# A hybrid mLSTM and attention layer on eight cores: x blocks loaded at once, new tokens' stages in one piece, tile 0 in another order, and single weight chunks in the ring

## The chip, the cores and the metric

The kernel runs on the 8 cores of one Trainium2 chip (trn2). The metric is the device time in microseconds of the slowest core. The profile is that of one execution, on the slowest of its cores (core 1 here). Engines are named as in the profile: PE (TensorE), PEld (its weight loads), DVE (VectorE), ACT (ScalarE), POOL (GpSimd), SP (SyncE, which only issues DMAs here).

## What is computed

One layer of a streaming encoder trunk, on 16 prompts of 2048 frames and on 16 running streams of 16 new frames. The model width is 1024. An RMS norm, one combined input projection, an mLSTM branch (causal convolution of width 4 and SiLU on q and k) and a banded softmax attention branch (QK norm per head), gates, a merge, an output projection and a residual:

```
h = rms_norm(x, norm_g);  z = h @ w_in + b_in
mq, mk, mv, mo, mz, mi, mf, aq, ak, av, az, gm, ga = split(z)
q, k  = split(silu(causal_conv([mq, mk])))            # conv state kept per stream
h_m   = sigmoid(mo) * rms_norm(mlstm(q, k, mv, mi, mf))   # chunkwise, states C, n, m
h_a   = attend(rms_norm(aq), rms_norm(ak), av)            # own chunk + 8 chunks back, learned bias
u_m   = (h_m * silu(mz)) @ w_bm;  u_a = (h_a * silu(az)) @ w_ba
y     = x + (sigmoid(gm) * u_m + sigmoid(ga) * u_a) @ w_out
outputs: y, and for both sets of streams C, n, m, the last 3 conv rows, the last k and v rows
```

## The kernel before

**Tiles.** Each core has 2 prompts, cut into 8 tiles of 512 tokens (0 to 7; 3 and 7 end a prompt), and 2 x 16 new tokens (tile SM). The small tile's steps run beside those of tile 0, and its last projections beside tile 1. A tile's hidden state is kept transposed (`hT`, 128 x 8 x 512) so that weights and tokens meet on PE without further turning.

**Groups.** A tile's work on PE is 68 groups, each 8 matmuls of 128x512 that gather into one of three banks `pA` (gb uses two). `fm` groups (mq, mk, mo, mz, az, aq, ak, gm0, gm1, ga0, ga1; 4 each, L647) use one weight chunk, `tm` groups (mv, av; L659) and `go` groups (wout0, wout1; L851) read all four chunks of their piece, `gb` (wb0, wb1; L836) is the merge's projection. Between them stand light steps: xl/xa/xb (load an x block; sum of squares on ACT L895 and rsqrt on POOL L1446/L1449, scaling on DVE L1104; PE's transposes L629 and DVE's copy L1112), ft/fu/fv (convolution: ACT L940, L946, three taps on DVE L1182, tanh L985, product L1190; QK norm: squares L952, the sum on PE L667, Ln and Exp L990/L993, DVE L1198, L1237; z gates), gt/sc/gc (gates), ma to mh (mLSTM), as/am/ap/an/at (attention: scores L760, exp L1052, mask L1461 or L1309, values L776), co and ko (cached outputs through `stage`, L1245, L1252) and el/eb (bias).

**The order.** `plan()` puts everything in one list. `group_list()` gives the groups integer places; a light step gets a place between them by a table of numbers. Every engine walks the same list and does its own part of each step, in order; semaphores tie them. So a step that waits holds everything behind it on its engine, DMA issues on SP's and POOL's queues included.

**The ring.** Weights are 17 pieces of 4 chunks of 256 KB. The first use of a chunk loads it as float32 and casts it, on POOL's queue (`w_all`, L1375), into one of 12 places in `ring`, and SP writes it back to `wscr` (L1526); later tiles reload it from there on SP's queue (L1520). A load step `wl` stands in the list where its place is free. Chunks of fm and gb pieces go singly. mv, av, wout0 and wout1 are one load of four adjacent places, and wait for all four:

```
    for q, (g, c, n, t) in enumerate(loads):
        if w + n > NCHUNK:
            w = 0
        place.append(w)
        need.append(sorted({holder[x] for x in range(w, w + n) if holder[x] is not None}))
```

**The start.** SP loads the x blocks of tile 0 in turn into two buffers (`xin`, L1553), POOL issues the first eight chunks, then small constants and memsets (L1379 to L1390, with mixT and aqT, L1383 and L1384), then four chunks, then the rsqrts. The states of the new tokens come on ACT's queue (L863, L865).

## Time and profile before

| what | value |
|---|---|
| median of 3 runs | 1734.91 us (1730.11 to 1737.76) |
| the profiled execution | 1736.09 us |
| its span on core 1 | 1734.5 us (the eight cores: 1694.1 to 1734.5) |
| mean granted clock of PE on core 1 | 0.916 |
| busy: PE, DVE, ACT, POOL | 1367.6, 848.1, 812.4, 322.3 us |
| chain that ended last | PE 46%, DMA 15%, DVE 13%, issue 12%, ACT 9%, SPq 2% |

A busy PE is not a PE at full speed: the granted clock says which share of the time it ran at which of its levels of 1.2 and 2.4 GHz. In a row with brackets, the time in them is how long the engine stood idle before, and what ended it. Tile 0's first pass lies between 52 and 350 us, tile 1 up to 581, tiles 2 to 6 up to 1492, the last tile after that.

### The profile page before, as it was taken

What the parts mean: (1) busy time and instruction counts of PE and PEld (TensorE: products, weight loads), DVE (VectorE), ACT (ScalarE), POOL (GpSimd) and SP (SyncE); (2) the same over time, 40 slices, a digit from 0 to 9 for tenths busy, and PEclk for the clock granted to TensorE, in tenths of its full rate; (3) what the DMA queues carried; (4) which work ended last, traced back from release to release, by engine and by line L of the source; (5) the groups of instructions that cost most, each with busy time, mean ns of one, the idle gap of its engine ahead of it and who ended that gap; (6) DMA issues with size and microseconds to landing.
All of it is one profiled execution on the core that took longest, in us unless ns stands there. A gap on an engine that the chain in (4) does not pass through costs nothing.

```text
span 1734.5 us, 30017 instructions; the slowest of 8 cores (1694.1 to 1734.5 us)
## 1 busy us (share of the span) xinstructions
PE 1367.6 (79%) x8976; PEld 685.1 (39%) x8976; DVE 848.1 (49%) x1620; ACT 812.4 (47%) x1665; POOL 322.3 (19%) x509
## 2 busy tenths in 40 slices
PE   0557837797767899788986998799878987889857
PEld 0223314443433445444443444344434453434423
DVE  1453424653335744565456545663566455653422
ACT  1363524554433555455464545465545554455401
POOL 5110212113210112111221122112211131121211
PEclk9867968899988999899998999899989998999979
DMA  8375656337574255424725263526243634262274
GB/s 146 80 129 123 114 88 100 74 74 133 123 170 146 84 164 162 138 86 117 217 92 183 79 193 107 161 100 192 90 153 127 171 109 146 79 189 80 92 182 140
DMA packets 116727, 222.72 MB, mean 128 GB/s; under 512 B 24406, under 2 KB 29034, under 8 KB 111964
## 3 DMA queue, kind: packets, MB, share of 16 engines
q1 hardware_dynamic: 95076, 199.95, 39.7%
q0 software_dynamic: 18224, 20.20, 8.7%
q8 instruction: 79, 1.29, 0.3%
q10 hardware_dynamic: 3272, 0.65, 0.3%
...
## 4 chain that ended last, share of the span: by engine, by line
PE 46%; DMA 15%; DVE 13%; issue 12%; ACT 9%; SPq 2%; ACTq 1%; POOL 1%; DVEq 1%; POOLq 0%
PE ps_pA L647 22%; DMA wscr<-sb_ring 6%; PE ps_pA L659 5%; PE ps_pA L851 4%; DMA sb_ring<-wscr 4%; DVE sb_CA L1182 4%; PE ps_pA L836 4%; PE ps_pS L760 2%; PE ps_pXA L776 1%; ACT sb_CA L946 1%; DVE sb_aqT L1228 1%; SPq L1520 1%; DMA sb_ybuf<-x_p 1%; ACT sb_TH L985 1%; PE ps_pT L629 1%
## 5 line engine op out<-in xcount | busy, mean ns | idle before, releaser
L647 PE MATMUL ps_pA<-sb_hT,sb_ring 128*128 128x512 bf16 x2816 | 711.4, 400 | 13.4 <-DMA sb_ring<-wscr 5.2
L647 PEld LDWEIGHTS ps_pA<-sb_hT,sb_ring 128*128 128x128 bf16 x2816 | 272.2, 102 | 323.2 <-issue 78.3
L1052 ACT ACTIVATE sb_PT<-ps_pS 128x512 bf16<-128x512 f32 x280 | 167.5, 598 | 142.9 <-PE ps_pS L760 141.5
L851 PE MATMUL ps_pA<-sb_ring,sb_mixT 128*128 128x512 bf16 x512 | 134.7, 413 | 56.4 <-DMA sb_ring<-wscr 53.2
L978 ACT ACTIVATE sb_thg<-ps_pA,sb_bfm_h 128x512 bf16<-128x512 f32 x128 | 88.2, 689 | 172.3 <-PE ps_pA L647 131.8
L1182 DVE SCALAR_TENSOR_TENSOR sb_CA<-sb_zr,sb_cw,sb_CA 128x512 f32<-128x512 bf16 x192 | 146.0, 761 | 14.6 <-DVE sb_CA L1182 0.9
L760 PE MATMUL ps_pS<-sb_aqT,sb_KTr 128*128 128x128 bf16 x1120 | 112.2, 224 | 44.8 <-ACT sb_PT L1052 42.5
L1488 POOL TENSOR_TENSOR sb_mixT<-sb_scr 128x512 bf16<-128x512 f32 x64 | 90.1, 1408 | 300.6 <-DVE sb_scr L1350 280.2
L1350 DVE SCALAR_TENSOR_TENSOR sb_scr<-sb_thg,ps_pA 128x512 f32<-128x512 bf16 x128 | 85.4, 684 | 102.0 <-PE ps_pA L836 86.1
L659 PE MATMUL ps_pA<-sb_ring,sb_hT 128*128 128x512 bf16 x512 | 129.0, 398 | 6.5 <-DVE sb_QR L1198 4.3
L760 PEld LDWEIGHTS ps_pS<-sb_aqT,sb_KTr 128*128 128x128 bf16 x1120 | 79.4, 100 | 100.6 <-issue 73.5
L940 ACT ACTIVATE sb_zr<-ps_pA,sb_bfm 128x512 bf16<-128x512 f32 x64 | 44.2, 690 | 145.4 <-PE ps_pA L647 86.1
L1104 DVE TENSOR_SCALAR sb_xs<-sb_xin,sb_rsx 128x1024 bf16<-128x1024 f32 (+1 forms) x34 | 26.8, 789 | 157.2 <-POOL sb_rsx L1449 157.2
L1357 DVE SCALAR_TENSOR_TENSOR sb_ybuf<-ps_pA,sb_ybuf 128x512 f32<-128x512 f32 x68 | 46.7, 686 | 106.4 <-PE ps_pA L851 80.0
L851 PEld LDWEIGHTS ps_pA<-sb_ring,sb_mixT 128*128 128x128 bf16 x512 | 50.6, 104 | 114.1 <-issue 73.3
L964 ACT ACTIVATE sb_TH<-ps_pA,sb_bfm_h 128x512 bf16<-128x512 f32 x72 | 46.3, 643 | 102.7 <-PE ps_pA L647 99.7
L1454 POOL TENSOR_TENSOR sb_rho<-sb_wcol,sb_mhalf 128x4 f32<-128x4 f32 (+1 forms) x34 | 37.2, 1095 | 294.4 <-DVE sb_wcol L1275 294.3
L1198 DVE TENSOR_SCALAR sb_QR<-ps_pA,sb_bfm 128x512 bf16<-128x512 f32 (+1 forms) x72 | 49.8, 692 | 82.5 <-ACT sb_qsq L952 82.2
L1190 DVE SCALAR_TENSOR_TENSOR sb_qkT<-sb_TH,sb_CA 128x512 bf16<-128x512 bf16 x64 | 46.0, 719 | 77.7 <-ACT sb_TH L985 77.7
L629 PE MATMUL ps_pT<-sb_identb,sb_xs 128*128 128x128 bf16 (+1 forms) x272 | 22.2, 229 | 68.8 <-DVE sb_xs L1104 44.0
L776 PE MATMUL ps_pXA<-sb_Vr,sb_PT 128*128 128x65 bf16 x1120 | 46.1, 196 | 38.3 <-POOL sb_PT L1461 16.9
L659 PEld LDWEIGHTS ps_pA<-sb_ring,sb_hT 128*128 128x128 bf16 x512 | 49.5, 101 | 64.7 <-issue 18.4
...
## 6 DMA issues: line engine op xcount, KB each, us to landing
sb_ring<-wscr SPq DMA_DIRECT2D x364, 256.0 KB, 6.2
sb_ring<-wscr SPq DMA_DIRECT2D x28, 1024.0 KB, 5.9
...
sb_ybuf<-x_p SPq DMA_DIRECT2D x64, 256.0 KB, 3.9
y_p<-sb_ybuf SPq DMA_DIRECT2D x64, 256.0 KB, 2.5
sb_ring<-w_all POOLq DMA_DIRECT2D x52, 256.0 KB, 9.8
wscr<-sb_ring SPq DMA_DIRECT2D x52, 256.0 KB, 5.9
sb_ring<-w_all POOLq DMA_DIRECT2D x4, 1024.0 KB, 9.6
```

The costliest lines, as they stand in the source:

```text
L647: i = pe.matmul(pA[b][:, 0:NT], lhsT=wv[:, kc, :], rhs=hTv[p][:, kc, 0:NT], start=(kc == 0), stop=(kc == 7))
L659: pe.matmul(pA[b][0:n, :], lhsT=hTv[p][:, kc, c0:c0 + n], rhs=wv[:, kc, :], start=(kc == 0), stop=False)
L760: i = pe.matmul(pS[:, i4 * 128:(i4 + 1) * 128], lhsT=KTv[:, slot, h // 2, kt * 128:(kt + 1) * 128], rhs=aqv[sm][:, h, c0:c0 + 128], start= ...
L776: i = pe.matmul(pXA[:, o0:o0 + 65], lhsT=PTv(nk)[:, h, jj, :], rhs=Vv[:, slot, kt, h, :], start=(jj == 0), stop=(jj == nk - 1))
L836: i = pe.matmul(pA[b][:, 0:NT], lhsT=wbp[:, m, cc, :], rhs=src[:, cc, 0:NT], start=(cc == 0), stop=(cc == 3))
L851: i = pe.matmul(pA[b][0:n, :], lhsT=mixv[sm][:, dc, c0:c0 + n], rhs=wov[:, dc, :], start=(dc == 0), stop=(dc == 7))
L978: act.activation(out=thgv[sm][:, toff, 0:NT], in_=pb[:, 0:NT], func=AF.Tanh, bias=bfm_h[:, ch:ch + 1], scale=0.5).then_inc(*tick("a_thg", ...
L1052: act.activation(out=PT[:, nb * 512:(nb + 1) * 512], in_=pS[:, :], func=AF.Exp, scale=0.125) \
L1182: dve.scalar_tensor_tensor(out=acc, in0=z, scalar=cw[:, ch * 4 + jt:ch * 4 + jt + 1], in1=acc, op0=ALU.mult, op1=ALU.add).then_inc(*tick(" ...
L1198: dve.tensor_scalar(out=QR[qr][:, 0:NT], in0=pA[b][:, 0:NT], scalar1=bfm[:, ch:ch + 1], scalar2=None, op0=ALU.add).then_inc(*tick("d_qr", ...
L1350: dve.scalar_tensor_tensor(out=scrv[sm][:, m, 0:NT], in0=thgv[sm][:, 4 * m + d4, 0:NT], scalar=1.0, in1=pA[b][:, 0:NT], op0=ALU.add, op1=A ...
L1488: pool.tensor_tensor(out=mixv[sm][:, dc, 0:NT], in0=scrv[sm][:, 0, 0:NT], in1=scrv[sm][:, 1, 0:NT], op=ALU.add) \
```

## The change

1. **Start.** All four x blocks of tile 0 are loaded at once, into the two halves of `xin`, `scr` and `ybuf`; the step xa (squares, rsqrt) is split from a new step xc (scaling into two halves of `PT`), and tile 0's four xa stand before its first xc. POOL issues three chunks, waits for the third x block (`l_x2`) after its small constants, then issues nine. aqT's zeros are written by DVE, mixT's whole clearing is gone. st_C and st_n are loaded on SP's queue, after `d_xs` of block 3.
2. **Tile 0's order.** mq and mo in turn, mk and mz in turn; after ak and av come az with mq of tile 1 in turn, ga0 with mk of tile 1 in turn, then gm0.
3. **New tokens.** The convolution's taps, tanh and product of all eight channels are one set of operations each (through `scr`); QK norm has one sum, Ln and Exp for aq and one for ak; the z gates are formed once for mz and once for az; conv_s goes out for both streams together, k_s through `scr`.
4. **stage** is used in two halves (`st0`, `st1`) with their own semaphores.
5. **Ring.** Every load is one chunk, in any free place; a free list in order of release gives it. tm and go groups wait chunk by chunk.
6. **Distances.** LAG_AP 1.8 to 2.3; ft and fu of aq and ak later, those of mq and mk of tiles 0 and 1 as in the other tiles; attention starts 0.5 later (3 later in tile 0).
Some semaphores are merged.

The diff's core:

```diff
-LAG_AM, LAG_AP, LAG_AN, LAG_AT = 0, 1.8, 1, 2
+LAG_AM, LAG_AP, LAG_AN, LAG_AT = 0, 2.3, 1, 2
...
-    pair("mq", 0, None, 0)
-    pair("mk", 0, None, 0)
-    pair("mo", 0, None, 0)
-    pair("mz", 0, None, 0)
+    pair("mq", 0, "mo", 0)
+    pair("mk", 0, "mz", 0)
...
+        if i == 0:
+            pair("az", 0, "mq", 1)
+            pair("ga0", 0, "mk", 1)
+            pair("gm0", 0, None, 0)
+            continue
...
-            light += [(-3, s) for u, _ in x for s in u]
+            light += [(-3, (k, 0, j)) for k in ("xl", "xa") for j in range(4)] + [(-3, (k, 0, j)) for j in range(4) for k in ("xc", "xb")]
...
+    free, holder, place, need = list(range(NCHUNK)), {}, [], []
+    out = []
+    for s in [None] + raw:
+        if s is not None:
+            out.append(s)
+            for q in LN.get(s, ()):
+                if last_use[q] == s:
+                    free.append(place[q])
+        while free and len(place) < len(loads):
+            w = free.pop(0)
+            out.append(("wl", len(place)))
+            need.append(holder.get(w))
+            holder[w] = len(place)
+            place.append(w)
...
+        def xin_of(n):
+
+            return xinv[:, n % 2, :] if n not in (2, 3) else (scr[:, :], ybuf[:, 0:1024])[n - 2]
...
                     for dc in range(8):
-                        W.wait_ge(*at("o_mix", (t, dc)))
-                        i = pe.matmul(pA[b][0:n, :], lhsT=mixv[sm][:, dc, c0:c0 + n], rhs=wov[:, dc, :],
+                        q = LOADNO[s][dc // 2]
+                        W.wait_ge(*at(*arrival(q))); W.wait_ge(*at("o_mix", (t, dc)))
+                        i = pe.matmul(pA[b][0:n, :], lhsT=mixv[sm][:, dc, c0:c0 + n], rhs=v3(chunk(q), 2)[:, dc % 2, :],
...
+                    if sm:
+                        pe.matmul(pXA[:, 0:128], lhsT=blk64[:], rhs=qsqs[s[2]], start=True, stop=True).then_inc(*tick("p_ss", key))
...
+                elif kind == "ft" and s[2][0] == "m" and sm:
+                    W.wait_ge(*at("a_z", key)); W.wait_ge(*at("d_sz", 0)); W.wait_ge(*at("d_xs", (0, 2)))
+                    w4 = v3(cw[:], 8)
...
+                    dve.tensor_tensor(out=CAs, in0=zsv[:, :, :, 0:16], in1=tap(0), op=ALU.mult).then_inc(*tick("d_tap", (key, 0)))
+                    for jt in range(1, 4):
...
-                    dve.tensor_copy(out=stage[0:n, 0:512], in_=pT[0:n, 0:512]).then_inc(*tick("d_ko", key, ends=[("T", s)]))
+                    dve.tensor_copy(out=(scr if sm else stage)[0:n, h * 512:(h + 1) * 512], in_=pT[0:n, 0:512]) \
+                        .then_inc(*tick("d_ko", key, ends=[("T", s)]))
...
+                        elif q == 3:
+                            W.wait_ge(*at("l_x2", (0, 2)))
...
-                    if q == 7:
+                    if q == 2:
...
-                        pool.memset(mixT[:], 0.0)
-                        pool.memset(aqT[:], 0.0)
...
+                        W.wait_ge(*at("d_xs", (0, 3)))
+                        sp.dma_start(out=Cfs[g][:, :, 0:128], in_=st_C[g].rearrange("h k v -> k h v")).then_inc(*tick("l_sC", (g, "C"), 16))
```

Where the change moves instructions, three places.

POOL at the start, from the first weight chunks on (w_all) to the first x block's rsqrt (sb_rsx). Before, and then in the change:

```order
L1375 DMA sb_ring<-w_all 128x1024 x8
...
L1383 MEMSET sb_mixT 128x4096
L1384 MEMSET sb_aqT 128x4096
...
L1375 DMA sb_ring<-w_all 128x1024 x4
L1446 TENSOR_SCALAR sb_rsx<-sb_ssx 128x1
```

```order
L1444 DMA sb_ring<-w_all 128x1024 x3
L1447 DMA sb_wg<-w_g 128x288
...
L1454 MEMSET sb_mixT 128x8
L1455 MEMSET sb_mixT 128x16
L1444 DMA sb_ring<-w_all 128x1024 x9
L1511 TENSOR_SCALAR sb_rsx<-sb_ssx 128x1
```

The two whole memsets have left the line ahead of the rsqrts, and nine chunk issues stand behind the small ones where four stood.

ACT in the first groups of tile 0: sb_zr and sb_CA are one convolution's input and base, sb_CAs and sb_THs the new tokens', sb_GMT and sb_GMs the tanh of mo. Before, from one convolution to the next, and then in the change:

```order
L940 ACTIVATE sb_zr<-ps_pA,sb_bfm 128x512
L946 ACTIVATE sb_CA<-ps_pA,sb_cwb,sb_cw 128x512
L935 ACTIVATE sb_mixT<-ps_pA,sb_bfm 128x2x16
L944 ACTIVATE sb_convo<-ps_pA,sb_bfm 128x2x3
L946 ACTIVATE sb_CAs<-ps_pA,sb_cwb,sb_cw 128x32
L985 ACTIVATE sb_THs<-sb_CAs 128x32
L985 ACTIVATE sb_TH<-sb_CA 128x512
```

```order
L943 ACTIVATE sb_zr<-ps_pA,sb_bfm 128x512
L951 ACTIVATE sb_CA<-ps_pA,sb_cwb,sb_cw 128x512
L937 ACTIVATE sb_mixT<-ps_pA,sb_bfm 128x2x16
L947 ACTIVATE sb_convo<-ps_pA,sb_bfm 128x6
L996 ACTIVATE sb_TH<-sb_CA 128x512
L963 ACTIVATE sb_GMT<-ps_pA,sb_bfm_h 128x512
L963 ACTIVATE sb_GMs<-ps_pA,sb_bfm_h 128x32
```

The new tokens' base and tanh have left each channel, and the two operations of a group of mo stand between one convolution and the next.

SP in a middle tile, around the output projection: sb_ring<-wscr are the weight reloads, sb_ybuf<-x_p and y_p<-sb_ybuf the residual's load and the store of an output block. Before, and then in the change:

```order
L1505 DMA sb_ybuf<-x_p 128x512
L1595 DMA y_p<-sb_ybuf 128x512
L1520 DMA sb_ring<-wscr 128x4096
L1520 DMA sb_ring<-wscr 128x1024 x8
L1505 DMA sb_ybuf<-x_p 128x512
L1595 DMA y_p<-sb_ybuf 128x512
```

```order
L1582 DMA sb_ring<-wscr 128x1024 x10
L1570 DMA sb_ybuf<-x_p 128x512
L1668 DMA y_p<-sb_ybuf 128x512
L1582 DMA sb_ring<-wscr 128x1024
L1570 DMA sb_ybuf<-x_p 128x512
L1668 DMA y_p<-sb_ybuf 128x512
L1582 DMA sb_ring<-wscr 128x1024
```

The load of 4096 columns (wout1), which stood between the two halves of the output projection, is now single chunks that stand well ahead, and single reloads stand between the blocks of y.

## Rows read from the trace of the kernel before

**Rows 1.** Busy time by stretch (length; PE, PEld, DVE, ACT, POOL busy; clock, DMA share, GB/s)
```profile
0.00:52.24 52.24, 8.20 (x65) 7.17 (x65) 10.77 (x19) 8.18 (x13) 23.73 (x48) 1.00 0.78 151
52.24:154.37 102.13, 61.52 (x337) 28.02 (x335) 47.51 (x112) 48.82 (x125) 12.18 (x32) 0.74 0.54 99
154.37:228.08 73.71, 61.72 (x334) 25.57 (x333) 30.41 (x69) 35.80 (x90) 15.41 (x25) 0.87 0.63 110
228.08:350.00 121.92, 73.46 (x679) 42.81 (x676) 54.73 (x115) 48.40 (x108) 21.16 (x39) 0.80 0.50 89
...
581.30:767.30 186.00, 160.36 (x1067) 80.81 (x1066) 101.41 (x185) 98.65 (x197) 33.25 (x47) 0.95 0.43 131
```

**Rows 2.** Timeline of the start: start, length, engine, line, operation, [idle before <- what ended it]
```profile
14.24 3.50 POOL L1384 MEMSET sb_aqT<- 128x4096 bf16 x1
...
15.17 6.21 ACTq L865 DMA_DIRECT2D sb_ybuf<-st_n  x1
...
25.12 0.75 DVE L1104 TENSOR_SCALAR sb_xs<-sb_xin,sb_rsx 128x1024 bf16<-128x1024 f32 x1 [4.70 <-POOL sb_rsx L1449]
...
27.13 1.06 ACT L895 ACTIVATE sb_xs<-sb_xin 128x1024 bf16<-128x1024 f32 x1 [3.21 <-PE ps_pT L629]
...
29.45 0.76 DVE L1104 TENSOR_SCALAR sb_xs<-sb_xin,sb_rsx 128x1024 bf16<-128x1024 f32 x1 [1.08 <-POOL sb_rsx L1449]
...
43.35 3.58 PE L620 MATMUL ps_pXA<-sb_ident_f,sb_stage 6*128 6x6 f32 x16
...
47.23 0.73 DVE L1104 TENSOR_SCALAR sb_xs<-sb_xin,sb_rsx 16x1024 bf16<-16x1024 f32 x1
...
48.69 0.29 DVE L1112 TENSOR_TENSOR sb_hTs<-ps_pT,sb_gx 128x128 bf16<-128x128 bf16 x1 [0.72 <-PE ps_pT L629]
```

**Rows 3.** PE's waits, 52 to 154 us: for whom, us in total, times, longest
```profile
PE ps_pA L647 <- ACT sb_CA L946: 20.7, 7, 5.6
```

**Rows 4.** Groups by line, 52 to 350 us: DVE's taps of the small tokens
```profile
L1182 DVE SCALAR_TENSOR_TENSOR sb_CAs<-sb_mixT,sb_cw,sb_CAs 128x32 f32<-128x32 bf16 x24 | 6.0, 251 | 22.5 <-ACT sb_CAs L946 20.7 <-DVE sb_CAs L1182 0.3
```

**Rows 5.** PE's waits, 154 to 350 us
```profile
PE ps_pT L629 <- DVE sb_stage L1252: 20.5, 1, 20.5
...
PE ps_pXA L667 <- ACT sb_qsq L952: 9.2, 8, 1.9
```

**Rows 6.** The chain of work, 240 to 262 us: start, length, what
```profile
253.52 4.08 DMA k_s<-sb_stage
```

**Rows 7.** Timeline, two rows of tile 1
```profile
497.14 1.26 PE L776 MATMUL ps_pXA<-sb_Vr,sb_PT 128*128 128x65 bf16 x20 [13.70 <-POOL sb_PT L1461]
...
541.98 3.05 PE L647 MATMUL ps_pA<-sb_hT,sb_ring 128*128 128x512 bf16 x8 [3.52 <-DMA sb_ring<-wscr]
```

**Rows 8.** PE's groups by line, 581 to 1492 us (tiles 2 to 6)
```profile
L647 PE MATMUL ps_pA<-sb_hT,sb_ring 128*128 128x512 bf16 x1761 | 427.2, 389 | 2.4 <-DMA sb_ring<-wscr 1.7 <-ACT sb_QR L972 0.7
L851 PE MATMUL ps_pA<-sb_ring,sb_mixT 128*128 128x512 bf16 x320 | 85.0, 414 | 40.2 <-DMA sb_ring<-wscr 40.2
...
L776 PE MATMUL ps_pXA<-sb_Vr,sb_PT 128*128 128x65 bf16 x720 | 29.1, 195 | 12.1 <-DVE sb_PT L1309 10.2 <-DVE sb_ha L1327 1.3 <-issue 0.7
...
L667 PE MATMUL ps_pXA<-sb_qsq,sb_blk 128*128 128x512 bf16 x40 | 15.8, 396 | 13.1 <-ACT sb_qsq L952 12.9
```

**Rows 9.** DMA issues of the page: count, KB each, us from issue to landing
```profile
sb_ring<-wscr SPq DMA_DIRECT2D x364, 256.0 KB, 6.2
sb_ring<-wscr SPq DMA_DIRECT2D x28, 1024.0 KB, 5.9
...
sb_ring<-w_all POOLq DMA_DIRECT2D x52, 256.0 KB, 9.8
wscr<-sb_ring SPq DMA_DIRECT2D x52, 256.0 KB, 5.9
```

**Rows 10.** Timeline of the last tile: a group after a wait, and a dense stretch
```profile
1661.69 5.50 PE L851 MATMUL ps_pA<-sb_ring,sb_mixT 128*128 128x512 bf16 x16 [13.01 <-DMA sb_ring<-wscr]
...
1689.20 12.25 PE L647 MATMUL ps_pA<-sb_hT,sb_ring 128*128 128x512 bf16 x56 [0.18 <-DVE sb_scr L1350]
```

More of the change, by code:

```diff
@@ L267, in plan, with loads_of @@
-    LN = {s: load_no(s) for s in raw if s[0] in ("fm", "tm", "gb", "go")}
+        whole = name in TM or name[:4] == "wout"
+        for c in range(4) if whole else (s[3],):
+            if (s[1], name, c) not in load_of:
+                load_of[(s[1], name, c)] = len(loads)
+                loads.append((PIDX[name], c))
+    def loads_of(s):
+        t, name = 0 if s[1] == SM else s[1], piece_of(s)
+        return [load_of[(t, name, c)] for c in (range(4) if name in TM or name[:4] == "wout" else (s[3],))]
@@ L268, in plan @@
+    LN = {s: loads_of(s) for s in raw if s[0] in ("fm", "tm", "gb", "go")}
     last_use = {}
     for s in raw:
[L270 to L280 removed]
@@ L289, in plan @@
     first = {}
-    for k, (g, c, n, t) in enumerate(loads):
-        first.setdefault((g, c), k)
+    for k, piece in enumerate(loads):
+        first.setdefault(piece, k)
     bank, n = {}, 0
@@ L307, in numbered @@
 def numbered(test):
-    line = [s[1:] for s in ORDER if test(s)]
+    line = [s[1:] for s in ORDER if len(s) > 2 and test(s)]
     return {k: i for i, k in enumerate(line)}, line
@@ L324 @@
 for _s in ORDER:
-    if _s in LOADNO and FIRST[LOADS[LOADNO[_s]][0:2]] == LOADNO[_s] and LOADNO[_s] not in FIRST_USE.values():
-        FIRST_USE[_s] = LOADNO[_s]
+    for _q in LOADNO.get(_s, ()):
+        if FIRST[LOADS[_q]] == _q and not any(_q in v for v in FIRST_USE.values()):
+            FIRST_USE.setdefault(_s, []).append(_q)
 HT_END = {t: [s for s in ORDER if s[0] in ("fm", "tm") and s[1] == t][-1] for t in range(9)}
@@ L861, in scalar_program @@
                 act.dma_start(out=dst[:], in_=src).then_inc(*tick("l_const", dst.name, 16))
-            for j in range(2):
-                act.dma_start(out=Cfs[j][:, :, 0:128], in_=st_C[j].rearrange("h k v -> k h v")).then_inc(*tick("l_sC", (j, "C"), 16))
-                with nc.allow_non_contiguous_dma("one column"):
-                    act.dma_start(out=Cfs[j][:, :, 128:129], in_=st_n[j].rearrange("h (k o) -> k h o", o=1)) \
-                        .then_inc(*tick("l_sC", (j, "n"), 16))
             for C.pos, s in enumerate(ORDER):
@@ L1069, in vector_program @@
             W = Waits(dve)
+            dve.memset(aqT[:], 0.0)
+            dve.memset(aqs, 0.0).then_inc(*tick("d_set", "zeros"))
             W.wait_ge(*C.total("l_const"))
@@ L1184, in vector_program @@
                 elif kind == "fu" and s[2][0] == "m":
[L1185 to L1190 removed]
+                    ch, th, ca = QCH[s[2]] + s[3], THN[key] % 2, ZN[key] % 3
```

464 lines of the change are left out of this document (246 added, 218 removed).

## Prediction

> **What bounds the kernel now.** I read the busy times by stretch first, with the stretches cut at the tiles. TensorE (PE) is the busiest engine in all of them, but the share differs [rows 1]. In a middle tile it works 160.4 of 186.0 us at a granted clock of 0.95; in the first 52.24 us it works 8.2; in the three stretches up to 350 us it works 61.5 of 102.1, 61.7 of 73.7 and 73.5 of 121.9 us, with the clock at 0.74 to 0.87. A clock between 1.2 and 2.4 GHz is a mixture of the two levels, so there PE pays twice: it stands, and works at half speed for part of what is left. The room is therefore in the start, in tile 0 and in the waits of the middle tiles, and I read each of these places in the view that names its last waiter: the timeline of the start, PE's waits from 52 to 350 us, PE's groups by line from 581 to 1492 us, and single rows of tiles 1 and 7.
>
> **Start.** Before, GpSimd (POOL) clears mixT and aqT, 3.50 us each, ahead of the rsqrt that the first x block waits for; DVE's first scaling starts at 25.12 [rows 2]. The blocks follow each other at 4.33 us (25.12 to 29.45), since square, rsqrt, scale, transposes and copy make one chain. x0's transposes take 3.58, and the last small block, scaled, transposed and copied, 1.75 (47.23 to 48.98). PE's first projection starts at 52.24. After: the memsets are gone from POOL (7.0 us earlier, 18.1), the four blocks are loaded at once, each into a buffer of its own, and their squares (1.06 each on ACT) leave the chain, so four blocks at 4.33 - 1.06 = 3.27, x0 and two small blocks make 13.1 + 3.6 + 3.5 = 20.2: 38.3. That is **-14**. If only one memset counts, because the first x block or the constants arrive later, it is -10.5; if x0 runs beside the blocks, -17.5. The state loads st_C and st_n, up to 6.21 us of issue each on ACT's queue, move to SP's, after the scaling of block 3. They delay the write-backs behind them there, and so the reuse of the chunks. The 12 chunks loaded first cover it: the next is used 12 groups of 3.5 us, 42 us, later, and takes 5.9 to write back its place's old chunk and 9.8 to land [rows 9]. Of four issues, 25 us at most, all but some 0 to 3 us fit; I take nothing.
>
> **First 16 groups of tile 0 (102.1 us).** PE stood 20.7 us before projections for ScalarE (ACT) to empty a bank (its row for the taps' base, L946) [rows 3]. In the old order mq and mk come alone: each group hands ACT three large operations and five small ones, and the small ones sit in the same line. The 24 small taps alone kept DVE 6.0 us busy and 22.5 idle, nearly all of it for ACT [rows 4]. The change puts mo between mq's groups and mz between mk's, so that ACT's and DVE's chain of one convolution lies under two groups of PE, and makes the small taps one set of 8 operations. What is left is the busiest engine. That is PE with 61.5 us at a clock of 0.74, 61.5 x 0.74 = 45 at full clock; ACT has 48.8 and DVE 47.5, each some 5 less with the small work in one piece. A clock that rises only in part adds about 10: I take 56, **-46**. Bounds: 45 (-57), and 75, where half of the idle time stays (-27).
>
> **Groups 17 to 32 (73.7 us).** PE waited 9.2 us in eight pieces before the sums of squares, four small ones for each of aq and ak beside the large ones [rows 5]; they become one matmul each, and fu comes later by 0.4 to 2 groups. With a little clock: 63, **-11** (bounds 0 and -15).
>
> **228 to 350 us.** The longest wait of the kernel is here: 20.5 us, PE's transposes for DVE's copy into stage [rows 5]. The copy waited for the store of the previous half, k_s, which was issued behind a write-back on SP's in-order queue and itself took 4.08 us [rows 6]. The change writes k_s from scr, in two halves, so no copy waits for a store here. aqT's zeros now come from DVE, and the merge of tile 0 waits for k_s to be out of scr, some 60 groups later: nothing. mq and mk of tile 1 now run in turn with az and ga0, not alone, which saves as in the first stretch, though less, since gm0 and the small attention are here too. 121.9 - 20.5 - 1 - 5 = 95, **-27**; bounds -15 (a third of the wait comes back as another wait for SP) and -35.
>
> **Tile 1.** One reload came 3.52 us late [rows 7]; the ring's free list issues it when any chunk is free: **-4**. The 13.70 us for a mask on POOL, which also issues the first loads of the weights, stay: nothing in the change takes them away.
>
> **Tiles 2 to 6.** In this stretch the output projection (of the tile before, tiles 1 to 5) waited 40.2 us in all for its weights, and no other projection waits to speak of: 2.4 for 1761 matmuls at L647 [rows 8]. The reason is the place in the ring. wout1 is one load of four adjacent chunks, issued when the last of the four is free; counted in the order before, that is 1 group before its first use, in the order after, where any free chunk will do, 11, 10, 9 and 8 groups for its four chunks. A tile has 68 groups in 186 us, 2.7 us each, so the lead becomes 22 to 30 us against a landing time of 6.2 [rows 9]. All of the 40.2 goes. After such a wait PE also works its first group at the half rate: in the last tile 16 matmuls took 5.50 us [rows 10], where at the rate of the dense stretch (56 in 12.25, 0.219 each) they take 3.5, so 2.0 more. Five times: 10. Together **-50**; bounds -25 (half of it is the next wait of the ring or of DVE) and -60. SP issues 84 more loads, on a queue that is not the bound (no chain of the profile names it above 2%, SPq). PE's added waits, one for each chunk, cost nothing where the chunk has landed. The single reloads now stand between the output blocks' loads and stores of y on SP's queue, and such a store waits for DVE; what they can lose there is one group, 2.7 us, out of 22 or more.
>
> Here the trace and a rule stand against each other. 256 KB land in 6.2 us and 1024 KB in 5.9 [rows 9], so four single loads cost nothing in latency if they are under way together; one after another they would be 24.8 us, 2.9 more than a lead of 8 groups. The Trainium skill ("DMA: Bandwidth & Descriptors", section on bandwidth) says to batch DMAs to at least 1 MiB, and its fit for one DMA on GpSimd's path, 2.0 us and the bytes over 436 GB/s (section on the anatomy of one DMA), gives by estimate 10.4 us for four singles and 4.4 for one piece. By that the 28 pieces would cost 28 x 6.0 = 168 us more wherever nothing covers them; the rows show no such growth with size.
>
> **Last tile.** The same wait, for wout1 of tile 6, stands alone at 1661.69, 13.0 us long, with the half rate behind it: **-15** (bounds -8, -17).
>
> The wider spacing of the steps (attention's lag, fu of the QK norm, tile 0's attention later) I cost at nothing: it moves light steps under other groups. If the cover fails, the price is a wait like those for PT, below.
>
> **Sum.** 14 + 46 + 11 + 27 + 4 + 50 + 15 = 167, against the profiled run of 1736.1 us (1.2 us above the median of the runs shown, 1734.9): **1569 us**. Its own range, from the bounds taken half at a time, is 1540 to 1605.
>
> **Rivals.**
> (b) Tile 0 gives half: the two conv stages are chains through ACT, DVE and ACT again, and turn into waits on DVE, or the clock stays low as it is there now (0.74 to 0.87). 84 becomes 42: 1611. For it: in that stretch ACT and DVE are already at 47% busy and in order; against it: in tiles 1 to 6 the same groups in turn run at 0.95.
> (c) More goes: the spacing takes the 12.9 us of waits for qsq and the 10.2 for PT in tiles 2 to 6 [rows 8] and the 13.7 in tile 1: 1569 - 37 = 1532. For it: it moves just those steps. Against: they wait for ACT, which gets no less to do.
> (d) Half of the waits for wout come back under another name, such as y's buffers or POOL's mix: 1569 + 33 = 1602.
> (e) Slower. The single loads of the four whole pieces (112 where there were 28) stand one by one on SP between y's stores, and each comes late. Exposed by 167 / 112 = 1.5 us each, the gain is gone; at the landing time less one group, 6.2 - 2.7 = 3.5, it is 392 us on top of the forecast: about 1960. Against it: 364 loads of this size, on this queue, cost L647 2.4 us in five tiles. If only the fourth of each piece is late by 2.9, it is 28 x 2.9 = 81: 1650. That is how the page's rule would show.
> (f) Nothing changes: the waits are only where DVE's or ACT's work would hold PE anyway. About 1736. Against: the waits named end with a DMA or a store, and ACT and DVE are busy for just over half of a middle tile.
>
> **Chances.** Forecast 0.49, (b) 0.22, (c) 0.14, (d) 0.08, (e) 0.04, (f) 0.03. The range leaves out (e), (f) and the ends of the others: 1525 to 1640; its upper end holds (b) and (d) together (1644) nearly. A measurement of this kernel tells 0.5%, some 8.7 us, from no change. Faster by more: 0.93; within it: 0.03; slower: 0.04.
>
> **What would show it.** Right: first projection near 38 us; group 17 about 95; the end of tile 0's first pass (350 before) near 250; no wait of PE for stage's copy; waits of L851's successor for its weights under 5 us in tiles 2 to 7, and tiles of about 176 us. Wrong: PE waiting for a single reload; tile 0's clock still under 0.8; a wait for DVE where the banks were; y's stores holding loads on SP.

## The result, and the profile after

The changed kernel takes 1644.62 us (median) beside 1736.34 of the kernel before; the ratio is 0.947, with a 95% interval of 0.942 to 0.952. Forecast were 1569, with a range up to 1640. The gain is real and a little over half of what was forecast: the profiled run went from a span of 1734.5 to one of 1636.4 us, 98.1 less, where the sum said 167. In some executions of any kernel here the cores of a die run at a lower clock and the time is longer; ratios and intervals leave these out, the medians in us do not.

The stretches of the kernel after, cut at the same places as [rows 1] (length; PE, PEld, DVE, ACT, POOL busy; clock, DMA share, GB/s). The third cut is taken at the first group of az, 225.88 before; the 228.08 of [rows 1] lies one group later:

```profile
0.00:39.89 39.89, 8.20 (x65) 7.17 (x65) 13.95 (x21) 8.06 (x13) 17.25 (x46) 1.00 0.95 183
39.89:112.12 72.23, 47.28 (x305) 23.48 (x303) 32.86 (x63) 43.89 (x107) 15.13 (x38) 0.82 0.98 142
112.12:200.37 88.25, 62.39 (x330) 25.40 (x329) 40.27 (x81) 33.42 (x77) 15.18 (x22) 0.83 0.60 105
200.37:329.70 129.33, 84.44 (x691) 48.60 (x690) 52.33 (x108) 51.94 (x112) 23.56 (x41) 0.78 0.47 83
329.70:547.22 217.52, 173.70 (x1238) 88.68 (x1235) 105.29 (x201) 100.64 (x206) 51.87 (x86) 0.91 0.61 140
547.22:723.72 176.50, 158.71 (x1060) 80.37 (x1059) 105.10 (x190) 98.51 (x197) 33.73 (x47) 0.96 0.53 142
```

| stretch | before, us | after, us | moved | forecast | moved, median of cores |
|---|---|---|---|---|---|
| start, to the first projection | 52.2 | 39.9 | -12.4 | -14 | -14.1 |
| groups 1 to 16 | 102.1 | 72.2 | -29.9 | -46 | -30.9 |
| groups 17 to 32 | 71.5 | 88.2 | +16.7 | -11 | +15.0 |
| az to tile 1's gates | 124.1 | 129.3 | +5.2 | -27 | -0.7 |
| tile 1 | 231.3 | 217.5 | -13.8 | -4 | -1.9 |
| tiles 2 to 6 | 911.2 | 859.6 | -51.6 | -50 | -47.7 |
| the last stretch | 242.0 | 229.6 | -12.4 | -15 | -11.4 |

The columns before and after are each the slowest core of one run (core 1, then core 4). The last column takes, for each stretch, the median over the six cores of each run whose records of PE are complete. It differs where one core is not like the others: in tile 1 core 1 took 231.3 us before, the other five 215 to 226.

So the start, the middle tiles and the end went about as said, and tile 0's first pass (the three stretches from group 1 to tile 1's gates) did not: 84 us forecast, 8 came. The 76 that are missing there are more than the whole gap of 69; tile 1, on these two cores, gave part of it back. PE's clock in tile 0 is still 0.78 to 0.83, and PE stands for 25 to 45 us of each stretch.

**Start.** The timeline after, to be read beside [rows 2]:

```profile
1.99 3.47 DVE L1089 MEMSET sb_aqT<- 128x4096 bf16 x1 [1.99 <-PEq L384]
...
17.75 0.57 POOL L1514 TENSOR_TENSOR sb_rsx<-sb_rsx,sb_mhalf 128x1 f32<-128x1 f32 x1
...
20.47 0.19 DVE L1092 TENSOR_SCALAR sb_bfm_h<-sb_bfm 128x44 f32<-128x44 f32 x1 [14.73 <-DMA sb_relc<-relb_c]
...
21.46 0.75 DVE L1127 TENSOR_SCALAR sb_PT<-sb_xin,sb_rsx 128x1024 bf16<-128x1024 f32 x1
...
24.62 0.75 DVE L1127 TENSOR_SCALAR sb_PT<-sb_xin,sb_rsx 128x1024 bf16<-128x1024 f32 x1
...
27.88 0.74 DVE L1127 TENSOR_SCALAR sb_PT<-sb_scr,sb_rsx 128x1024 bf16<-128x1024 f32 x1
```

DVE clears aqT before it has anything to do, the four rsqrts are one after another on POOL (the first power at 17.75), and the scalings follow at 3.16 and 3.26 us (3.27 said). The first scaling is at 21.46 instead of 18.1. That is not POOL's doing: its first power ends at 18.32, although POOL stood 3.75 us for the third x block and then issued nine chunks. DVE itself stands until 20.47 for the load of small constants (relb_c) and prepares them until 21.46; this is the late arrival of the constants that the prediction named as a bound of this step. The first projection is at 39.89 (38.3 said).

**Tile 0.** PE's waits after, from 39.9 to 112.1, from 112.1 to 200.4 and from 200.4 to 329.7 us (for whom, total, times, longest); the answers to [rows 3, 5]:

```profile
PE ps_pA L654 <- ACT sb_QR L976: 16.5, 3, 6.8
PE ps_pA L654 <- ACT sb_CA L951: 4.1, 3, 2.0
```

```profile
PE ps_pA L666 <- DVE sb_QR L1237: 9.3, 2, 5.0
PE ps_pXM L749 <- DVE sb_hm L1345: 6.6, 1, 6.6
```

```profile
PE ps_pXA L786 <- DVE sb_has L1392: 9.5, 2, 6.4
PE ps_pS L770 <- ACT sb_PT L1071: 8.1, 7, 2.1
PE ps_pT L833 <- DVE sb_KTr L1381: 5.6, 1, 5.6
```

The wait for stage (20.5) and the nine us before the sums of squares are gone, and so is most of the old wait for the taps' base. In their place stand waits for the z gates (QR) and for DVE's hm, has and KTr: many short waits, not one large stall. They name the last waiter only; what lies behind them is looked for on POOL, SP and DVE, below.

**Tiles 2 to 6.** PE's groups by line after, the answer to [rows 8]:

```profile
L654 PE MATMUL ps_pA<-sb_hT,sb_ring 128*128 128x512 bf16 x1762 | 425.2, 387 | 4.8 <-ACT sb_QR L979 4.5 <-DVE sb_ybuf L1424 0.4
L859 PE MATMUL ps_pA<-sb_ring,sb_mixT 128*128 128x512 bf16 x320 | 78.7, 390 | 0.0
...
L770 PE MATMUL ps_pS<-sb_aqT,sb_KTr 128*128 128x128 bf16 x720 | 69.6, 219 | 26.8 <-ACT sb_PT L1071 25.5
...
L786 PE MATMUL ps_pXA<-sb_Vr,sb_PT 128*128 128x65 bf16 x720 | 28.8, 194 | 0.0
L677 PE MATMUL ps_pXA<-sb_qsq,sb_blk 128*128 128x512 bf16 x40 | 15.7, 391 | 5.5 <-ACT sb_rstd L1009 5.5
```

The output projection (L859) waits for nothing any more, where 40.2 us stood. The squares fell from 13.1 to 5.5 and the values (L786) from 12.1 to 0, while the scores (L770) went from 22.1 to 26.8. The DMA issues of the page, the answer to [rows 9]:

```profile
sb_ring<-wscr SPq DMA_DIRECT2D x476, 256.0 KB, 4.3
sb_ring<-w_all POOLq DMA_DIRECT2D x68, 256.0 KB, 7.5
wscr<-sb_ring SPq DMA_DIRECT2D x68, 256.0 KB, 6.9
```

There are 476 reloads of 256 KB where there were 364 and 28 large ones, and their median from issue to landing is shorter (4.3 us, 6.2 before).

### The profile page after: what moved, and what is told of

Same layout as the page of the kernel before. It is cut to its first block, busy times and chain, and to the rows that moved or that the text cites. A ratio compares the mean times of both kernels' runs of the same rounds, so it can differ in the third digit from the quotient of the medians.

```text
span 1636.4 us, 30181 instructions; the slowest of 8 cores (1613.1 to 1636.4 us)
## 1 busy us (share of the span) xinstructions
PE 1340.9 (82%) x8954; PEld 680.7 (42%) x8954; DVE 859.8 (53%) x1580; ACT 808.3 (49%) x1640; POOL 330.3 (20%) x519
## 4 chain that ended last, share of the span: by engine, by line
PE 52%; DVE 12%; issue 11%; ACT 11%; DMA 9%; SPq 2%; POOL 1%; ACTq 1%; DVEq 1%; POOLq 0%
PE ps_pA L654 27%; DMA wscr<-sb_ring 6%; PE ps_pA L846 4%; DVE sb_CA L1220 4%; PE ps_pA L666 4%; PE ps_pA L859 3%; PE ps_pS L770 3%; DMA sb_ybuf<-x_p 2%; ACT sb_CA L951 1%; PE ps_pXA L786 1%; ACT sb_TH L996 1%; ACT sb_PT L1071 1%; PE ps_pA L644 1%; DVE sb_ybuf L1424 1%; DMA sb_relc<-relb_c 1%
## 5 line engine op out<-in xcount | busy, mean ns | idle before, releaser
L654 PEld LDWEIGHTS ps_pA<-sb_hT,sb_ring 128*128 128x128 bf16 x2816 | 267.8, 101 | 320.6 <-issue 78.3
L770 PE MATMUL ps_pS<-sb_aqT,sb_KTr 128*128 128x128 bf16 x1120 | 110.3, 222 | 66.8 <-ACT sb_PT L1071 64.5
L1553 POOL TENSOR_TENSOR sb_mixT<-sb_scr 128x512 bf16<-128x512 f32 x64 | 86.5, 1351 | 274.5 <-DVE sb_scr L1417 251.7
L770 PEld LDWEIGHTS ps_pS<-sb_aqT,sb_KTr 128*128 128x128 bf16 x1120 | 78.9, 99 | 123.2 <-issue 91.6
L859 PE MATMUL ps_pA<-sb_ring,sb_mixT 128*128 128x512 bf16 x512 | 125.8, 392 | 2.7 <-POOL sb_mixT L1553 2.4
L666 PE MATMUL ps_pA<-sb_ring,sb_hT 128*128 128x512 bf16 x512 | 124.4, 387 | 0.1
L957 ACT ACTIVATE sb_qsq<-ps_pA,sb_bfm 128x512 bf16<-128x512 f32 x64 | 44.0, 687 | 87.6 <-PE ps_pA L654 87.4
L1444 POOL DMA_DIRECT2D sb_ring<-w_all x68 | 38.0, 566 | 200.3 <-DMA wscr<-sb_ring 133.7
L859 PEld LDWEIGHTS ps_pA<-sb_ring,sb_mixT 128*128 128x128 bf16 x512 | 49.4, 101 | 56.1 <-issue 10.4
L1374 DVE TENSOR_TENSOR sb_PT<-sb_PT,sb_EBM 128x1024 bf16<-128x1024 bf16 (+1 forms) x64 | 49.6, 776 | 42.5 <-ACT sb_PT L1071 42.5
L1237 DVE TENSOR_SCALAR sb_QR<-ps_pA,sb_bfm 128x512 bf16<-128x512 f32 x64 | 47.6, 744 | 43.6 <-ACT sb_qsq L957 41.4
```

The source lines that it names most:

```text
L654: i = pe.matmul(pA[b][:, 0:NT], lhsT=wv[:, kc, :], rhs=hTv[p][:, kc, 0:NT], start=(kc == 0), stop=(kc == 7))
L666: pe.matmul(pA[b][0:n, :], lhsT=hTv[p][:, kc, c0:c0 + n], rhs=v3(chunk(q), 2)[:, kc % 2, :], start=(kc == 0), stop=False)
L770: i = pe.matmul(pS[:, i4 * 128:(i4 + 1) * 128], lhsT=KTv[:, slot, h // 2, kt * 128:(kt + 1) * 128], rhs=aqv[sm][:, h, c0:c0 + 128], start= ...
L859: i = pe.matmul(pA[b][0:n, :], lhsT=mixv[sm][:, dc, c0:c0 + n], rhs=v3(chunk(q), 2)[:, dc % 2, :], start=(dc == 0), stop=(dc == 7))
L1374: dve.tensor_tensor(out=PTv(nk)[:, hs, lo:hi, :], in0=PTv(nk)[:, hs, lo:hi, :], in1=EBMv[:, hs, e0:e0 + hi - lo, :], op=ALU.mult).then_inc ...
L1553: pool.tensor_tensor(out=mixv[sm][:, dc, 0:NT], in0=scrv[sm][:, 0, 0:NT], in1=scrv[sm][:, 1, 0:NT], op=ALU.add) \
```

## Experiments

Two views suggested the first theory. POOL's waits for a write-back, in the first 600 us, before and after (the lines are the kernels' own):

```profile
POOL sb_ring L1375 <- DMA wscr<-sb_ring: 48.4, 6, 19.3
```

```profile
POOL sb_ring L1444 <- DMA wscr<-sb_ring: 133.7, 17, 19.5
```

In tile 0's first pass alone, before (52.2 to 350 us) and after (39.9 to 329.7 us), they are:

```profile
POOL sb_ring L1375 <- DMA wscr<-sb_ring: 9.3, 3, 6.5
```

```profile
POOL sb_ring L1444 <- DMA wscr<-sb_ring: 101.0, 13, 16.2
```

In tile 1 they hardly changed: 39.0 before, 32.7 after. And the chain of the changed kernel near the end of groups 17 to 32 (start, length, what):

```profile
169.50 16.18 DMA wscr<-sb_ring
...
187.62 4.25 DMA wscr<-sb_ring
...
192.41 0.63 POOL sb_ring L1444
...
193.45 0.56 POOL sb_rsx L1514
194.01 1.01 POOL sb_rho L1519
195.11 0.42 DVE sb_hm L1345
...
195.67 0.70 PE ps_pXM L749 x4
```

A write-back landed 16.18 us after its issue. SP stood for it before a reload and issued the next write-backs behind that; POOL's next chunk load waited for one of these; the rsqrt and the power of the mLSTM's norm stood behind that load in POOL's line, and DVE and PE behind those. SP's waits from 30 to 350 us show what the write-backs stand behind: reloads that wait for PE to be done with a place (the largest sum, nearly all of it after 200 us), then bias loads, conv stores and state stores that wait for DVE:

```profile
SPq L378 <- PE ps_pA L654: 114.9, 19, 20.3
SPq L378 <- DVE sb_EBM L1111: 31.0, 2, 19.2
SPq L378 <- DVE sb_stage L1305: 30.2, 2, 24.5
...
SPq L378 <- DVE sb_mfin L1176: 20.5, 2, 20.0
```

Theories: (1) this line of write-backs; (2) the chain of ACT and DVE in tile 0, by the order of its groups or the distances of the steps; (3) the DMA engines, which are full from 39.9 to 112 us (share 0.98).

All ratios below are to the kernel before on the same chip, so that the changed kernel, 0.947, can be compared with each.

**Write-backs four groups early (e1).**

```diff
+GROUPS = [s for s in ORDER if s in LOADNO and s[1] != SM]
+AHEAD = {}
+for _i, _s in enumerate(GROUPS):
+    for _q in FIRST_USE.get(_s, ()):
+        AHEAD.setdefault(GROUPS[max(_i - 4, 0)], []).append(_q)
...
-                for q in FIRST_USE.get(s, ()):
+                for q in AHEAD.get(s, ()):
```

> The changed kernel, with SP issuing the write-back of each weight chunk four groups earlier in the list (bias loads, state stores and conv stores then stand behind more write-backs, not ahead of them). Theory 1 (in tile 0 the weight supply runs through two in-order queues: write-backs stand late on SP, POOL waits for them before the next first load, and rsx, zh, vu and rho of POOL stand behind that wait): POOL's waits for write-backs, 32.6 us from 39.9 to 112 and 40.4 from 112 to 200, fall to less than half, the stretch from the first projection to tile 1's gates (289.8 us) becomes 15 to 35 us shorter, the time about 1610 to 1630. Theory 2 (the chain ACT, DVE, ACT of the convolutions in turn with the gates) and theory 3 (the new tokens' cache loads fill the DMA engines): within 5 us of the changed kernel, 1644.

1607.43 us, 0.928 (0.924 to 0.932), 33 us below the changed kernel by the ratios. POOL's waits:

```profile
POOL sb_ring L1449 <- DMA wscr<-sb_ring: 5.8, 2, 4.3
```

133.7 us became 5.8. The gain lies in groups 17 to 32 (88.2 to 74.0) and in tile 1 (217.5 to 196.7). The first 16 groups did not move (72.2 to 75.9), and the stretch from az little (129.3 to 123.7; by the median of cores 125.7 to 123.8). Theory 1 holds for groups 17 to 32 and for tile 1. In tile 1 the kernel before had the same waits, so these 20 us are a gain beyond the forecast, not a part of what was missing. No run puts the early write-backs into the kernel before.

**Cache loads later (e2), and the same on e1 (e8).**

```diff
-    light += [(5, ("al", SM, 0, 0)), (5.1, ("al", SM, 0, 1))]
+    light += [(20, ("al", SM, 0, 0)), (20.1, ("al", SM, 0, 1))]
```

> The changed kernel, with the first loads of the new tokens' k and v caches at group 20 where they stand at group 5. Theory 3 (they fill the DMA engines, whose share is 0.98 from 39.9 to 112 us, and delay weights and write-backs): first 16 groups 72.2 to some 60 us, time 1620 to 1635. Theory 1: the write-backs land a little sooner, 0 to 8 us less. Theory 2: no change.

> The kernel with the early write-backs (e1) and the new tokens' cache loads at group 20 instead of group 5. In e1 the DMA engines are busy all the time in the first 16 groups (share 1.00). Theory 3 in this form (once the write-backs run early, the DMA engines are the bound there): the first 16 groups 75.9 to some 66 us, time 1595 to 1600. Rival (they are full because they have slack to fill, and no engine waits for them): within 4 us of 1607.

0.953 (0.949 to 0.958) and 0.936 (0.931 to 0.940): neither is faster than the kernel it was made from. In e2 the share of the DMA engines in the first 16 groups fell from 0.98 to 0.75, and the stretch took 72.2 us as before. Theory 3 falls in both forms.

**Attention's and the QK norm's distances as before (e4).** In tile 0 attention keeps its later start, and the QK norm gets the old distances of the other tiles (1.6 and 3.2), not tile 0's own (1.2 and 1.7; see e15).

```diff
-LAG_AM, LAG_AP, LAG_AN, LAG_AT = 0, 2.3, 1, 2
+LAG_AM, LAG_AP, LAG_AN, LAG_AT = 0, 1.8, 1, 2
...
-                    light += [(k + 1, ("fv", i, name, c4)), (k + 2.1, ("ft", i, name, c4)), (k + 3.6, ("fu", i, name, c4))]
+                    light += [(k + 1, ("fv", i, name, c4)), (k + 1.6, ("ft", i, name, c4)), (k + 3.2, ("fu", i, name, c4))]
```

> The changed kernel with the old distances in all tiles: attention's lag 1.8, ft and fu of aq and ak at 1.6 and 3.2 after the group, attention 0.5 earlier in tiles 1 to 7. The prediction costed the wider spacing at nothing: within 5 us of 1644. Rival (the spacing is what took the waits for PT from 42.5 us of the whole run to 64.5): 10 to 20 us faster, 1625 to 1635. Other rival (it took away the waits for the sums of squares in the middle tiles): 10 to 25 us slower.

0.945 (0.939 to 0.950): not told apart from the change. This part of the spacing is worth nothing that shows, as forecast.

**Gates earlier, on e1 (e5).**

```diff
-        g0 = at[("fm", i, "aq", 0)] - 0.5 if i else at[("fm", 0, "mk", 0)] - 0.5
+        g0 = at[("fm", i, "aq", 0)] - 0.5 if i else at[("fm", 0, "mq", 1)] - 0.5
...
-    g0 = at[("fm", 0, "mk", 0)] + 1.5
+    g0 = at[("fm", 0, "mq", 1)] + 1.5
```

> The kernel with the early write-backs (e1), and the input and forget gates of tile 0 and of the new tokens six groups earlier, beside mq and mo instead of mk and mz. With the write-backs early, the first 16 groups still take 75.9 us, nearly all of what is lost in the second eight, where gates, z gates, bias and convolution stand together on ACT and DVE. Theory (that crowd is the chain there): the first 16 groups take 60 to 66 us and the time falls by 8 to 14 us against e1, to about 1595. Rival (the chain is the convolution with mz itself: TH, QR and CA buffers in turn): within 4 us of e1's 1607.

0.933 (0.929 to 0.938): no gain; the first 16 groups took 74.7 us. Moving the gates does not help there.

**Tile 0's old order, alone (e3) and with the old distance on e1 (e6).** The old order with all else as in the change (e3) has no time: in it the engines would wait for each other for ever. With mq alone in its turn and the product four groups later, a fourth convolution needs one of CA's three buffers, and the product that would free one waits for a tanh that stands behind it on ACT. So the old order needs the old short distance of the convolution in tiles 0 and 1, and in e6 the two were undone together; the new tokens' conv outputs are placed after the last bias load.

```diff
-    pair("mq", 0, "mo", 0)
-    pair("mk", 0, "mz", 0)
+    pair("mq", 0, None, 0)
+    pair("mk", 0, None, 0)
+    pair("mo", 0, None, 0)
+    pair("mz", 0, None, 0)
...
+                elif i < 2:
+                    light += [(k + 1.2, ("ft", i, name, c4)), (k + 2.7, ("fu", i, name, c4))]
```

> The kernel with the early write-backs (e1), with tile 0's groups in the old order (mq, mk, mo, mz one after another; az, ga0, then mq and mk of tile 1) and the old short distances of the convolution in tiles 0 and 1 that this order needs. The prediction's step (the turn order is worth some 30 us of tile 0): 1630 to 1645. Rival (new tokens' stages in one piece gave the gain, the order gives nothing or costs): 1595 to 1612.

1591.52 us, 0.918 (0.912 to 0.923): not 25 us slower, but some 17 faster than e1. By itself that would say that the order was a loss. The next runs take the two apart.

**Old places in the ring, on the change (e7).** Four adjacent places for mv, av, wout0 and wout1, issued when the last is free; the loads stay single.

```diff
+        if piece4(q) and w + 4 > NCHUNK:
+            w = 0
+        place.append(w)
+        need.append(holder[w])
...
+        while q < len(loads) and all(need[x] is None or pos[last_use[need[x]]] < i for x in range(q, q + (4 if piece4(q) else 1))):
```

> The changed kernel with the old places in the ring: mv, av, wout0 and wout1 take four adjacent places and are issued when the last of them is free, still as single loads of 256 KB. The prediction's step (the wait for wout1 comes from its short lead): the waits before L859 return, 45 to 55 us in tiles 1 to 6, and the time is 1695 to 1715, 50 to 70 us above the changed kernel. Rival (the number and size of the loads did it): no more than 10 us above 1644.

1678.67 us, 0.972 (0.966 to 0.977), 43 us above the change by the ratios. The wait is back, in the size that it had; PE's row for the output projection in tiles 2 to 6:

```profile
L866 PE MATMUL ps_pA<-sb_ring,sb_mixT 128*128 128x512 bf16 x320 | 85.4, 415 | 39.9 <-DMA sb_ring<-wscr 39.9
```

So what removed it is the lead of the loads. The number and size of the loads changed nothing: single loads with the old places wait as the large ones did. (In tile 0, e7 is 12 us shorter than the change in groups 17 to 32 and 6 longer behind them, part of why the sum is under the 50 to 70 expected; the reason was not looked for.)

**The old distance of the convolution alone, on e1 (e10) and on the change (e13); the old order with it, on the change (e9).** e10's and e13's edit is the last hunk of e6's, e9 is e6 without the early write-backs.

> e1 (early write-backs, the change's order) with only the old short distances of the convolution in tiles 0 and 1 (ft 1.2, fu 2.7 groups after the group, instead of 2 and 4). If the distances, not the order, gave e6 its gain over e1: 1588 to 1597. If the order did: within 5 us of 1607, or slower, as the shorter distance makes ACT wait in line for DVE.

> The changed kernel with only the old short distances of the convolution in tiles 0 and 1, write-backs as in the change. If the two causes add: 1644 - 22, 1618 to 1626. If the late write-backs hide it (PE would stand for POOL's line instead): 1638 to 1648, as e9 did with the old order and the old distances together (1640).

> The changed kernel with tile 0's groups in the old order and the old short distances of the convolution in tiles 0 and 1, the write-backs as in the change. Theory A (the turn order is itself a loss, apart from the write-backs): 1620 to 1632, some 16 us below the changed kernel, as e6 stands to e1. Theory B (the turn order does harm only by what it does to the line of write-backs, or only where these are early): within 5 us of 1644. The prediction's step (the order is a gain of tens of us, which e6 has already spoken against): above 1660.

| order of tile 0, distance | write-backs as in the change | four groups early |
|---|---|---|
| new, 2 and 4 (the change; e1) | 0.947 | 0.928 |
| new, 1.2 and 2.7 (e13; e10) | 0.928 (0.925 to 0.932) | 0.911 (0.906 to 0.917) |
| old, 1.2 and 2.7 (e9; e6) | 0.942 (0.935 to 0.948) | 0.918 (0.912 to 0.923) |

The distance costs 32 us (of 1735) in the left column and 29 in the right; the write-backs cost 33 and 30. They add, and together they are 62 us. Of these some 45 lie in tile 0's first pass (289.8 us in the change, 245.3 in e10), against the 76 missing there; most of the others are the gain in tile 1. At the same distance the new order is the better one, by 23 us in the left column; in the right it is ahead by 11, but the intervals overlap. Stretch by stretch it moves time: in the first 16 groups it saves 16 us (64.4 in e13 against 80.7 in e9, 63.7 in e10 against 80.7 in e6), and in groups 17 to 32 it costs 12 to 15 (87.6 against 75.2, 78.7 against 63.4). So the order is another part of why groups 17 to 32 grew. e6 had been faster than e1 for its distance, in spite of its order.

Why the distance matters stands in DVE's waits for ACT's tanh before its product, from 0 to 350 us, in the kernel before, the change and e10:

```profile
DVE sb_qkT L1190 <- ACT sb_TH L985: 11.3, 6, 3.6
```

```profile
DVE sb_qkT L1228 <- ACT sb_TH L996: 58.5, 16, 6.7
```

```profile
DVE sb_qkT L1235 <- ACT sb_TH L1003: 17.0, 9, 4.8
```

With the write-backs early but the wide distance (e1) the wait is 59.3, and with the short distance alone (e13) 16.8, so it follows the distance. A step of the list is done by ACT and DVE at the same place. With the product four groups behind in tile 0, tanh stands on ACT behind the next groups' zr, CA and z gates, and DVE, in order, stands at the product until it comes, with the next taps behind it. The first 16 groups of e10:

```profile
40.30:104.00 63.70, 44.15 (x305) 21.71 (x302) 33.41 (x64) 43.98 (x108) 16.36 (x38) 0.86 1.14 174
```

63.7 us where the change has 72.2, with PE at 0.86. In e13 the first 16 groups are short too (64.4), and so is the stretch from az to the gates (103.4, 129.3 in the change), while groups 17 to 32 (87.6) and tile 1 (220.0) stay as long as in the change: there POOL still waits for write-backs,

```profile
POOL sb_ring L1446 <- DMA wscr<-sb_ring: 156.3, 18, 19.4
```

so the two causes act in different stretches, the distance in groups 1 to 16 and from az on, the write-backs in groups 17 to 32 and in tile 1, which is why they add.

**The old order and distance for the first 16 groups alone, on e1 (e11).**

> e1 with the old order and distances for the first 16 groups alone (mq, mk, mo, mz), and the change's order for az, ga0, mq and mk of tile 1. e6 was shorter than e1 by 13 us up to the end of av and by 10 us from there to tile 1's gates. If each block of the order acts by itself: 1595 to 1600. If the second block is the one that matters: 1603 to 1610; if the first: 1588 to 1594.

0.925 (0.920 to 0.930), not told apart from e1. The expectation's 13 and 10 us come from a cut of e1 one group late; with the cut at the first group of az, as in all the others, e6 is 5.8 us shorter than e1 in the first 32 groups and 17.3 from there to tile 1's gates. e11 is 5.9 shorter in the first 32 groups (144.0 against 149.9) and no shorter from az (124.6 against 123.7), where the convolution of tile 1 kept the wide distance. So the second block is the one that matters for e6's gain.

**Write-backs six groups ahead, on e6 (e12).**

> e6 (early write-backs, old order of tile 0) with the write-backs six groups ahead instead of four. If the write-backs still hold POOL back in places: 3 to 8 us below e6, 1584 to 1588. If four groups are enough, as POOL's waits for them, gone in e1, say: within 3 us of 1591.

0.918 (0.913 to 0.923), no different from four.

**Further along the same line, on e10: gates early (e14), aq's and ak's old distances in tile 0 (e15), convolution at 0.9 and 1.8 (e16).**

```diff
+                if name[0] == "a" and i == 0:
+                    light += [(k + 0.5, ("fv", i, name, c4)), (k + 1.2, ("ft", i, name, c4)), (k + 1.7, ("fu", i, name, c4))]
```

> e10 (early write-backs, old short distances) with the gates of tile 0 and of the new tokens beside mq and mo, as in e5. If the gates are the next thing in the line of ACT and DVE now that the distances are short: 5 to 12 us below e10's 1585. If they only move the same work: within 4 us.

> e10 with the old distances of aq and ak in tile 0 as well (0.5, 1.2 and 1.7 groups after the group, instead of 1, 2.1 and 3.6). Groups 17 to 32 take 78.7 us in e10 and took 71.5 before. If the wide distance is the cause there too: 70 to 74 us there, time 1576 to 1582. If not (the new tokens' sums stand there in one piece, with Ln and Exp that wait for each other): within 3 us of 1585 or slower by the waits for the squares, 9.2 us before.

> e10 with a still shorter distance of the convolution in tiles 0 and 1: taps 0.9 and product 1.8 groups after the group, instead of 1.2 and 2.7. If the loss grows with the distance as such: 3 to 10 us below 1585. If there is a best distance, where ACT's tanh just finds the taps done: 0 to 10 us above.

0.912 (0.909 to 0.916), 0.909 (0.907 to 0.911) and 0.909 (0.905 to 0.913): 1582.84, 1577.17 and 1574.01 us. None is told apart from e10's 0.911, though in e15 groups 17 to 32 went from 78.7 to 74.0 and in e16 to 66.2, with the first 16 groups longer (70.5).

**All of it (e17), and the short distance in every tile (e18).**

```diff
-                    light += [(k + 2, ("ft", i, name, c4)), (k + 4, ("fu", i, name, c4))]
+                    light += [(k + 1.2, ("ft", i, name, c4)), (k + 2.7, ("fu", i, name, c4))]
```

> The changed kernel with early write-backs, the distances of the convolution in tiles 0 and 1 at 0.9 and 1.8, those of aq and ak in tile 0 as before, and the gates beside mq and mo. If the parts add: 1560 to 1570. If they all remove the same waits: 1570 to 1578, as e15 and e16 alone.

> e17 with the convolution's distance in tiles 2 to 7 at 1.2 and 2.7 instead of 2 and 4. If the wide distance costs the middle tiles too: 10 to 40 us below e17. If it is there what keeps PE from waiting (as in the kernel before, where it stood at 2 and 4): 0 to 20 us above.

e17: 1578.08 us, 0.910 (0.907 to 0.913), so the parts remove the same waits. e18: 0.925 (0.921 to 0.929), 25 us slower. In the profiles it is the tiles that follow which grow: by the median of cores tile 1, where tile 2's convolution runs, by 5 us, and tiles 2 to 6 by 12. PE's waits from 660 to 1350 us do not name one cause: those for the mLSTM's hm and SW rose (9.0 to 17.0 and 6.5 to 13.4), those of the scores for their exponent fell (25.8 to 13.7).

The wide distance is right from tile 2 on, where it also stood before, and wrong in tiles 0 and 1. Versions e10 and e14 to e17 are the fastest; the lowest median, e16's 1574.01, is 9% below the kernel before and 4% below the change.

## Why the prediction was wrong, point by point

**Start: right, near enough.** -12.4 for -14; the rsqrt and the pace of the blocks came as worked out, the first scaling 3.4 us later, for the constants.

**Groups 1 to 16: right in direction, two thirds in size** (-29.9 for -46, near its bound of -27). "What is left is the busiest engine" was the failed step: half of the miss is the chain of tanh and product, since with the old distance the stretch takes 63.7 to 64.4 us, where 72.2 were measured and 56 forecast. The other half stays open.

**Spacing at nothing: wrong.** The sentence named attention's lag, the QK norm's fu and tile 0's attention, and for attention's lag and the QK norm e4 and e15 show no price. The convolution's distance in tiles 0 and 1, which the diff changes beside them, was not costed. It is some 30 us, 8 of them in the first 16 groups and most of the rest from az on. The distance of 2 and 4 came from tiles that need it (e18), and a distance counted in groups is another time where ACT and DVE have more to do for each group.

**Groups 17 to 32: wrong in sign; the stretch from az: nothing where 27 were forecast.** +16.7 for -11, and +5.2 (-0.7 by the median of cores) for -27. The waits named did go: stage's 20.5, the small squares. In groups 17 to 32 a line took their place that the prediction had looked at from one side only. "The 12 chunks loaded first cover it" was the failed step: behind these 12 every first load waits for a write-back, the write-backs stand in SP's line mostly behind steps that wait for DVE, and POOL's own arithmetic stands behind the load. In tile 0's first pass these waits were 9.3 us before and are 101.0 in the change; with 1.5 left in e1, groups 17 to 32 take 74.0 us where they took 88.2. Here the prediction should have named what is queued behind POOL's wait, since it looked at the same write-backs on SP's queue. The new order adds some 12 us there (75.2 in e9, 87.6 in e13). From az on it is the distance again, for mq and mk of tile 1: 129.3 us become 103.4 with the old distance alone (e13); 97 were forecast.

**Tile 1: more on these two cores, by chance.** -13.8 for -4, but -1.9 by the median of cores, as core 1 was the slowest of all in this stretch before. On the profiled core the wait of 13.70 for the mask on POOL, which was said to stay, went; one of 18.9 for the scores' exponent (L770) is there instead, and falls to 7.4 with the early write-backs of e1.

**Tiles 2 to 6 and the last stretch: right, by the mechanism named.** -51.6 for -50 and -12.4 for -15; e7 brings the wait back with the old places alone. The rule of the Trainium skill ("DMA: Bandwidth & Descriptors", section on bandwidth), to batch to 1 MiB, does not decide here. Nor does the trace agree with the estimate of 168 us, which takes the Trainium skill's fit for GpSimd's path (section on the anatomy of one DMA) to loads on SP's queue: the single reloads landed in 4.3 us, and no projection of tiles 2 to 6 waited for them.

**Rivals.** Two numbers lie nearest to the 1644.62 measured, and both by luck: (b) and (d) together (1644), though the waits for wout did not come back under another name, and the milder form of (e) (1650), though no reload came late. In mechanism (b), tile 0 at half (1611), is the nearest, though tile 0 gave a tenth and not half, and by more causes than (b) has: its chain "through ACT, DVE and ACT again" is the one that the distance lengthens. The argument against it, that the same groups run in turn at 0.95 in tiles 1 to 6, was for other neighbours: there mq and mk stand beside wout0 and wout1, not beside mo and mz. Its rider, that the clock stays low, is seen too (0.78 to 0.83), but it does not decide: e13's first 16 groups took 64.4 us at 0.80, e10's 63.7 at 0.86. (c) came in part: in tiles 2 to 6 the waits before the squares (13.1 to 5.5) and the values (12.1 to 0) fell as it said, the scores' rose (22.1 to 26.8). (e) did not occur.

What stays open: the change with short distances and early write-backs is at 1574 to 1585, a few us above the forecast's 1569, and groups 1 to 32 there still take 137 to 142 us where 119 were forecast. Of tile 0's 76 missing us that leaves some 31. No run tells which of the new tokens' stages, the z gates or the half-rate clock holds them. One distance was never undone: tile 0's z gates went from 0.5 to 1 group behind their projection, and in e10 PE still waits 14.0 us for them (QR) in the first 32 groups.
